# Scan stage of a hybrid decoder step: the filler work of the next head pair is ordered anew and laid over all 56 slots, with fixed weight slots

### What is the reference?

```python
def rwkv_s5_mixer(h, shift_prev, wkv_prev, sre_prev, sim_prev, W):
    z = h @ W['w_in_ab']
    za, u = z[..., :D_A_PROJ], z[..., D_A_PROJ:]
    za_prev = jnp.concatenate([shift_prev[:, None, :].astype(za.dtype), za[:, :-1]], axis=1)
    zs = za + W['rwkv_mu'] * (za_prev - za)
    y_a, wkv_new = rwkv7_time_mix(zs, wkv_prev, W)
...
    r, k, v, dw, da, dg = jnp.split(zf, SPLITS_A, axis=-1)
    decay = jnp.exp(-DECAY_SCALE * jax.nn.sigmoid(W['rwkv_w0'] + jnp.tanh(dw) @ W['rwkv_w_up']))
    a = jax.nn.sigmoid(W['rwkv_a0'] + da @ W['rwkv_a_up'])
...
    def step(S, inp):
        r_t, w_t, k_t, v_t, kk_t, a_t = inp
        sa = jnp.einsum('bhvk,bhk->bhv', S, kk_t)
        S = (S * w_t[:, :, None, :]
             - sa[..., None] * (kk_t * a_t)[:, :, None, :]
             + v_t[..., None] * k_t[:, :, None, :])
        return S, jnp.einsum('bhvk,bhk->bhv', S, r_t)
...
    mod = cond @ W['w_ada'][layer] + W['b_ada'][layer]
```

### What does the change do?

The filler of a pair is laid over all of its 56 slots by cost, 4 for a projection matmul or a decay unit and 7 for a modulation strip. The units of r, k and v for the first two column chunks come first, with the six decay units among them, and those of the third chunk last. A modulation strip follows each of the units 1 to 6. In the ring the r and k weights have slot 3, the v weights slot 0, and the modulation strips slots 1 and 2 in turn. The edge columns between chunks get a third buffer.

```diff
@@ -153,10 +153,14 @@
+SCAN_SLOTS = {**{AT[kind, j]: slot for j in range(1, N_PAIR) for kind, slot in (("rk", 3), ("v", 0))},
+              **{AT["ada", n]: 1 + n % 2 for j in range(N_PAIR) for n in ada_batch(j)}}
+
+
 def slot_of(n):
 
     if n < AT_OUT[0]:
-        return n % 4
+        return SCAN_SLOTS.get(n, n % 4)
@@ -422,19 +426,29 @@
+Z_ORDER = [3 * zi + c for cs in ((0, 1), (2,)) for zi in range(3) for c in cs]
+
+
 def fill_plan():
 
     plan, period = {}, TILE_LAG * N_TILE
     for j in range(N_PAIR - 1):
-        first, last = (period * j if j else -PREP_LEAD), period * (j + 1) - 2 * ADA_PAIR - 1
-        steps = [("z", j + 1, *divmod(i, KT)) for i in range(3 * len(CHUNKS) * KT)]
-        for n in range(6):
-            steps.insert((n + 2) * KT + KT // 2 + n, ("lwa", j + 1, n, 0))
-        for s in range(first, last):
-            plan[s] = steps[len(steps) * (s - first) // (last - first):len(steps) * (s + 1 - first) // (last - first)]
-        for i, n in enumerate(ada_batch(j)):
-            plan.setdefault(last + 2 * i, []).append(("ada", n, 0, 0))
-            plan.setdefault(last + 2 * i + 2, []).append(("turn", n, 0, 0))
+        first, last = (period * j if j else -PREP_LEAD), period * (j + 1)
+        steps, batch = [], iter(ada_batch(j))
+        for u, n in enumerate(Z_ORDER):
+            for k in range(KT):
+                steps.append((4, ("z", j + 1, n, k)))
+                if k == KT - 2 and u < 6:
+                    steps.append((4, ("lwa", j + 1, u, 0)))
+            if 1 <= u <= ADA_PAIR:
+                steps.append((7, ("ada", next(batch), 0, 0)))
+        total, done = sum(cost for cost, _ in steps), 0
+        for cost, step in steps:
+            s = first + (last - first) * done // total
+            done += cost
+            plan.setdefault(s, []).append(step)
+            if step[0] == "ada":
+                plan.setdefault(s + 2, []).append(("turn", step[1], 0, 0))
@@ -538,7 +552,7 @@
-        self.edge = sb("chunk_edges", [P, 2, 2])
+        self.edge = sb("chunk_edges", [P, 3, 2])
@@ -2112,7 +2126,7 @@
-                add(t0, 1, m.edge[:, n % 2, c - 1:c])
+                add(t0, 1, m.edge[:, n % 3, c - 1:c])
@@ -3024,7 +3038,7 @@
-                cp(m.edge[:, n % 2, c:c + 1], banks[:, bank, t1 - t0 - 1:t1 - t0])
+                cp(m.edge[:, n % 3, c:c + 1], banks[:, bank, t1 - t0 - 1:t1 - t0])
```

### What does the profiler show before the change?

The page is one execution under the profiler, slowest core; times in us unless marked ns, Lnnn a source line. Parts: engine busy times, 40 slices in busy tenths (PEclk is TensorE's granted clock), DMA queues, the critical chain, the costliest instruction groups (busy, mean ns, idle before and its releaser), DMA issues.

```text
span 2290.1 us, 46290 instructions; the slowest of 8 cores (2274.3 to 2290.1 us)
## 1 busy us (share of the span) xinstructions
PE 2124.4 (93%) x20117; PEld 1835.0 (80%) x20117; DVE 1226.6 (54%) x2314; ACT 660.2 (29%) x1135; POOL 73.8 (3%) x133
## 2 busy tenths in 40 slices
PE   6999899998788987999999999999999999999997
PEld 4655555655567877798999999999999899888996
DVE  4247675666755887335545544555445883442412
ACT  5433443334333232413212111211121422332201
POOL 1000000000002100000000000000000000111000
PEclk7999999998778989999999999999999999999998
DMA  9310302204331230211111111111111123325694
GB/s 294 88 38 20 122 2 85 57 21 149 94 115 54 61 112 1 95 54 33 60 37 38 56 56 37 38 54 49 46 37 41 34 74 100 104 93 175 198 271 139
DMA packets 150382, 185.15 MB, mean 81 GB/s; under 512 B 4494, under 2 KB 139061, under 8 KB 149924
## 3 DMA queue, kind: packets, MB, share of 16 engines
q1 hardware_dynamic: 142712, 162.06, 22.9%
q0 software_dynamic: 6576, 19.48, 2.7%
q10 hardware_dynamic: 892, 0.65, 0.1%
HBM read 176.02 MB, written 6.14 MB: 80 GB/s over the span
## 4 chain that ended last, share of the span: by engine, by line
PE 72%; DVE 15%; issue 7%; ACT 4%; DMA 1%; ACTq 1%; POOL 0%; DVEq 0%; POOLq 0%
PE banks L979 69%; DVE work L1949 3%; DVE x_buffer L1955 3%; PE banks L983 3%; DVE mix_buffer L1949 2%; DVE w_lo L1949 2%; DVE work L1955 1%; ACT work L2902 1%; DVE work L1958 1%; DVE h_buffer L1955 1%; ACT L2902 1%; DMA weight_ring<-in_w_ada 1%; ACT x_buffer L2902 0%; ACTq L2915 0%; DVE mix_buffer L1955 0%
## 5 line engine op out<-in xcount | busy, mean ns | idle before, releaser
L1955 DVE SCALAR_TENSOR_TENSOR x_buffer<-banks,modT,x_buffer 128x684 f32<-128x684 f32 (+2 forms) x408 | 234.5, 575 | 134.6 <-PE banks L979 123.1
L1949 DVE TENSOR_TENSOR work<-work 128x64 f32<-128x64 f32 (+7 forms) x210 | 113.2, 539 | 309.3 <-ACT work L2902 303.6
L979 PE MATMUL banks<-h_hi,w_hi 128*128 128x342 f32 (+1 forms) x1152 | 245.8, 321 | 6.9 <-DVE h_lo L1955 5.6
L979 PE MATMUL banks<-h_hi,w_lo 128*128 128x342 f32 (+1 forms) x1152 | 245.4, 321 | 0.0
L979 PE MATMUL banks<-h_lo,w_hi 128*128 128x342 f32 (+1 forms) x1152 | 245.1, 320 | 0.0
L979 PEld LDWEIGHTS banks<-work 64*64 64x64 f32 (+4 forms) x4030 | 137.1, 143 | 117.5 <-issue 41.0
L979 PE MATMUL banks<-h_buffer,weight_ring 128*128 128x342 f32 (+1 forms) x672 | 230.8, 477 | 0.0
L979 PE MATMUL banks<-work 64*64 64x64 f32 (+5 forms) x4030 | 191.6, 264 | 38.7 <-DVE work L1958 15.0
L979 PEld LDWEIGHTS banks<-h_hi,w_hi 128*128 128x128 f32 x1152 | 193.8, 189 | 10.4 <-issue 6.6
L979 PEld LDWEIGHTS banks<-h_hi,w_lo 128*128 128x128 f32 x1152 | 194.6, 189 | 0.0
L979 PEld LDWEIGHTS banks<-h_lo,w_hi 128*128 128x128 f32 x1152 | 193.9, 189 | 0.0
(11 more groups left out here) (319 smaller groups left out, 3020.7 us busy)
## 6 DMA issues: line engine op xcount, KB each, us to landing
weight_ring<-in_w_ada SPq DMA_DIRECT2D x48, 1024.0 KB, 6.4
weight_ring<-in_w_up SPq DMA_DIRECT2D x32, 1024.0 KB, 5.9
weight_ring<-in_w_down SPq DMA_DIRECT2D x32, 1024.0 KB, 5.6
weight_ring<-in_diff_w_qkv SPq DMA_DIRECT2D x12, 1024.0 KB, 5.3
weight_ring<-in_w_out SPq DMA_DIRECT2D x8, 1024.0 KB, 5.6
weight_ring<-in_w_in_ab SPq DMA_DIRECT2D x12, 512.0 KB, 6.5
x_spill<-x_buffer SPq DMA_DIRECT2D x1, 4112.0 KB, 23.1
x_buffer<-x_spill SPq DMA_DIRECT2D x1, 4112.0 KB, 14.7
```

The lines of the kernel that those rows point to most:

```text
L979: return nc.tensor.matmul(out, lhsT, rhs, start=start, stop=stop)
L1949: do(v.tensor_tensor(out, x, y, op), *steps)
L1955: do(v.scalar_tensor_tensor(out=out, in0=x, scalar=s, in1=y, op0=o1, op1=o2), *steps)
```

### How fast was the old version?

| | before |
|---|---|
| median of 3 runs (lowest to highest) | 2305.19 us (2291.97 to 2309.27) |
| profiled execution, time | 2291.92 us |
| profiled execution, span of the slowest core (core 4) | 2290.1 us |
| spans of the 8 cores | 2274.3 to 2290.1 us |
| TensorE (PE) busy | 2124.4 us, 93% |
| VectorE (DVE) busy | 1226.6 us, 54% |
| ScalarE (ACT) busy | 660.2 us, 29% |
| granted TensorE clock, mean of core 4 | 0.955 |
| chain that ended last | PE 72%, DVE 15%, issue 7%, ACT 4%, DMA 1% |

### What happened to the run time?

The edit cost 1.5% of the run time.

| | before | after |
|---|---|---|
| median of 4 runs (lowest to highest) | 2307.23 us (2291.97 to 2314.69) | 2338.68 us (2336.76 to 2356.2) |
| ratio after / before | | 1.0151, 95% interval 1.0118 to 1.0185 |
| profiled execution, time | 2291.92 us | 2336.76 us |
| span of the slowest core | 2290.1 us (core 4) | 2335.0 us (core 2) |
| spans of the 8 cores | 2274.3 to 2290.1 us | 2288.1 to 2335.0 us |

The account below looks back on a forecast made before the run. In the scan of pairs 0 to 2 TensorE was taken to set the pace, and the VectorE-TensorE hand-over at a pair's middle and end. Gains of 8 + 7 less 5 made 10 us, so 2295 us, range 2276 to 2312.

Parts of the forecast that it names:

- the sum: Scan of pairs 0 to 2: 8 us of idle time plus 7 of clock less 5 of VectorE, a 10 us gain.
- the pair's end: Strip stretch ending a pair: TensorE's idle time falls from 6.8 to 4.1 us, winning 2.7 us a pair, 8 in all.
- VectorE's extra load at the ends: Pair ends: VectorE's parts of three third-chunk units, 573 ns each, cost 1.7 us a pair, 5 us in all.
- The clock term: Pair ends: 10.6 busy us at clock 0.57 become 8.4 at 0.72, winning 2.2 us a pair, 7 for three.
- The slower rival: Pair's end: VectorE binds the hand-over, three units lengthen it about 3 us a pair, nothing won earlier, giving 2314 us.
- I see no wait for weights that fixed slots would make: Weight ring: giving the weights fixed slots makes no wait for them; no time was counted for it.

Follow-up runs that it names:

- the first experiments: Four experiments on one chip, beginning with the kernel before run again without edit (ratio 0.9998, median 2320.25 us); 25 runs of the kernel before beside them had median 2328.52 us.

### Why was the prediction wrong?

The prediction was 2295 us, a gain of about 10 us, in a range of 2276 to 2312 us with 0.05 for slower by over 1%. Measured were 2338.68 us against 2307.23 us, a ratio of 1.0151 (1.0118 to 1.0185).

**The main cause: TensorE stands at the hand-over of the two PSUM banks that the filler shares.** The new order puts the next user of a bank one matmul, or one modulation strip, behind the unit whose result ScalarE and VectorE still have to take out of it. The kernel before had four matmuls there. In the scan of pairs 0 to 2 TensorE waited, on the core looked at, 14.3 us in 11 waits for the sigmoid of a decay unit, which stands behind a table load of 1.28 us and for which no core waited in that stretch before, and the waits for VectorE's mixing of a projected chunk with its neighbour token grew from about 10 to 15.4 us. With the decay units and strips moved into the middle of their projection unit, and the spread over 56 slots, the chunk order and the weight slots left as changed, those waits were 2.1 and 9.9 us, and the time went back to that of the kernel before (ratio 0.9975, 0.9922 to 1.0028, and once more 1.0003, 0.9973 to 1.0034). With decay units alone moved late in the kernel before, the sigmoid's waits grew from nothing to 17.5 us and the scan became 13 us longer.

**The step that failed** is the sum, which said that the change removes no work and counted idle time, clock and VectorE's parts at the end of a pair, but nothing for the distance between units on one bank in the other slots. It compared how much filler a slot has, not who holds the bank when the filler starts. On cores of ordinary clock (0.94 or more of full speed from 130 to 250 us) the scan ended at 726.9 us in place of 707.1, 19.8 us later, and 17.5 us of that came back when the hand-overs were moved apart: 9.8 us of TensorE's idle time and 7.7 us of its busy time, at a higher granted clock. So the waits themselves are about half of the missing term, and why the clock went with them isn't shown.

**What was said of the pair's end held in its direction, at half its size.** The forecast was that TensorE's idle time at the end of pair 1 would fall from 6.8 to 4.1 us and by 8 us for three pairs. In a stretch of 36 us at that end it was 4.1 us, but the slots had grown longer, so that such a stretch holds less of the work. Over the same 14 slots, the idle time went from 7.0 to 6.1 us at the end of pair 1 and from 22.3 to 18.7 us at the three ends together, 3.6 us less. In the 42 slots ahead of the ends, on which the forecast put nothing, it rose from 14.7 to 32.5 us. VectorE's extra load at the ends was put at 5 us; its busy time there rose by 3.5 us, from 81.3 to 84.8 us.

**The clock term** was put at 7 us. At the ends the clock did rise, from 0.88, 0.83 and 0.89 over the 14 slots of the three pairs to 1.00, 0.88 and 0.88. But over the scan TensorE's busy time didn't fall, it went from 505.4 to 508.5 us. With the hand-overs apart the mean clock from 250 us to the scan's end was 0.89 to 0.93 on the 16 profiled cores against 0.86 to 0.89 before, while idle time was still 3 to 11 us over the kernel before's; the two about cancel. Some 7 us of that idle time is a wait that moving the strips brought, for the bias of a strip. So even with the hand-overs apart the gain of 10 us wasn't there; whether an order without any such wait would have it, no run shows.

**The slower rival** that the prediction named, VectorE binding the end of the pair for 2314 us, was not what happened: the projection units of the third column chunk stood in the same slots, with VectorE as busy there, in the kernel with the hand-overs apart, which was as fast as before.

**"I see no wait for weights that fixed slots would make"** held: no wait of TensorE for a transfer shows from 150 to 700 us in any profile of these kernels.

**What stays open.** The scan on a core of ordinary clock accounts for about 20 of the 31 us between the medians, 17.5 of them shown to go with the hand-overs. The other 11 fit the lower early clock, which cost a core some 25 us (732.0 against 707.1 us in the unchanged kernel) and counts whenever one core has it, since the slowest core sets the time. In each of the four first executions of the changed kernel two to four cores had a mean clock of 0.933 to 0.946. The kernel before shows the same clock on the chip of the first experiments, and the changed kernel was free of it in a later profile, so the change isn't needed for it. Whether the change makes it more frequent can't be told from so few executions.

### What carries over to other kernels?

Before filler is re-ordered around an engine that takes its work in order, write down for every unit which bank it takes and how many instructions lie between the last write of that bank and its next user, and hold that against what must drain it, a table load of ScalarE included. Even filling of the slots buys nothing if one drain of 2 us stands between two units with a matmul of 0.5 us as cover. Put short side units into the middle of a long unit in the other bank, not at its end. And when two kernels are compared by stage, cut the stages at the same instructions: with windows of 36 us laid over each kernel's pair ends their idle time seemed to fall by 6.7 us, where it fell by 3.6.

### What did the runs show of the hardware?

The granted clock early in the kernel differs between cores, chips and executions of one program. With the kernel before, it was 0.97 to 0.99 from 130 to 250 us on all cores of one profile and 0.83 to 0.84 on all cores of another, though TensorE was busy most of the time in both: idle 9.7 to 10.2 us of these 120 in the first and 6.6 to 7.5 us in the second. Just ahead of that it is steady. Core 2 was granted 1.00 in each stretch of 6 or 10 us from 66 to 130 us in the first profile and 0.81 in each from 72 to 150 us in the second, with TensorE busy at least 9.5 of 10 us in both, and a projection matmul of 342 columns took 452 ns in the one and 526 ns in the other (means from 90 to 130 us). In the profile of the changed kernel cores 2 and 3 alone had the lower one. What makes a core settle at the one or the other isn't seen in these runs. It cost 25 us by the scan's end. A single pair of such cores sets the time of the whole kernel, so cores are best compared with cores of the same early clock.

A switch of ScalarE to the sigmoid's table took 1.32 us in the trace shown above, from the end of the instruction before the load (1.28 us) to the start of the sigmoid. In a wait of TensorE of 2.53 us for the bank that this sigmoid reads, it is about half, though ScalarE is busy only 28% of the span.
